# A two-block transformer kernel: the first projection block after norms n0 and n1 is issued by 128-row slices

## The chip, the cores and the metric

The kernel runs on one core of one Trainium2 chip. The metric is the device time of one execution in microseconds (us). Engines are named as in the profile: PE (TensorE matmul), PEld (its weight load), DVE (VectorE), ACT (ScalarE), POOL (GpSimd), SP (SyncE, which issues the weight loads).

## The reference, cut to what matters

Two blocks of two layers each run over 256 tokens of width 1024, beside 256 context rows. Only the norms of the first block and the projections that follow them are touched:

```
silu_c = silu(c); silu_cc = silu(c_ctx)
for i in range(2):                                  # layer 0: n0 and a_in, layer 1: n1 and b_in
    mod_x = silu_c @ w_mod[i] + b_mod[i]            # 3072 values: shift, scale, gate
    mod_c = silu_cc @ w_mod[i] + b_mod[i]
    hx = rms_norm(x, norm_g[i]) * (1.0 + sc_x) + sh_x
    hc = rms_norm(ctx, norm_g[i]) * (1.0 + sc_c) + sh_c
    # layer 0: hx @ a_w_in -> q, k, v, z; q and k are normed per head and rotated, then attention
    # layer 1: hx @ b_w_in -> q, k, v, z; neighbourhood attention
    x = x + g_x * yx; ctx = ctx + g_c * yc
```

After that come a dense layer pair and a mixture of experts, which the change does not touch.

## The kernel before, in words

Five engine programs are written out by hand; each engine runs its list in order, and semaphores are the only order between engines. `xs` holds the 2 x 256 rows (4 tiles of 128 tokens).

**Weights.** A unit is 512 rows x 512 columns of a weight (1 MB). SP loads units in a fixed order into the ring `raw` (3 places; the first six after these have places of their own, `first_raw_h` and `first_raw_q`). A whole unit is split on chip into a high part (`w_hi`, ACT, L844) and a low part (`w_lo`, DVE, L1244), each in a ring of 3. A raw place is free for SP's next load when `w_lo` is done. Units of `w_mod` are not split: PE multiplies them as they are (`mod_unit`, L2043).

**Products.** For one block of 512 columns, `half_group` takes rows 0-511 (half 0) or 512-1023 (half 1), in four chunks of 128 rows, and issues three products for each chunk (high x high, high x low, low x high; L2021 to L2023). A block has four groups, one for each of banks 0 to 3; a group is one tile of 128 tokens in a_in's first blocks and 128 output columns in b_in. The kernel before finishes group after group, within each half.

**Norm.** `norm_diag` makes diagonal matrices of the row factors. For each chunk c of 128 features, PE multiplies four tiles with the diagonals into bank 4 + c % 4 (L2073, `norm_chunks`): this transposes and scales. DVE (even c, L1374) or ACT (odd c, L898) applies gain and shift into `work`, ACT rounds to `h_hi` (L904), DVE subtracts to `h_lo` (L1358). From chunk 4 on PE waits until the `h_lo` of the chunk four before is done, before it takes the bank again.

**Modulation row in n0.** Gain and shift of chunks 4 to 7 come from `w_mod` units that PE multiplies into bank 7 in the middle of the first block (`mod_units(1, 0, 1)`). ACT copies the bank to `mod_row` (`keep_mod_row(1)`, L868), PE turns it (`turn_mod(1)`, L2056), DVE adds the bias (`add_mod_bias(1)`, L1286) and makes the gains. In ACT's and DVE's lists this, with the split of a_in's second unit, is the function `second_half`.

**After a_in's blocks 0 to 2** ACT empties each group (`evac_a`, L1057, to one of three `prob` places), DVE and POOL norm and rotate the heads (12 jobs j = 0 to 11, first instruction L1609), PE turns the result (`turn_qk`, L2382), and ACT copies it to `q_a` (L1075). ACT can empty group j only when job j - 3 has read its place (semaphore `a_qk_normed`), and takes up the copies to `q_a` only after all four groups of the block. In `turn_qk` the fourth job of a block needs the first one's copy, because three banks serve four jobs.

## Time and profile before

| | |
|---|---|
| median of 3 runs | 1863.91 us (1863.04 to 1865.94) |
| profiled execution, its own time | 1861.32 us |
| its span, first to last instruction | 1859.5 us |
| PE busy | 1734.7 us (93%) |
| DVE, ACT, POOL busy | 650.2, 531.0, 66.1 us |
| mean granted PE clock | 0.991 |

Busy times are sums over the span. An idle time of PE counts only where nothing makes up for it later. The stage of n0 and the first a_in block lies at 24 to 62 us from the span's start, the rest of a_in at 62 to 164 us, n1 and the first b_in block at 300 to 328 us.

### The profile page before, as it was taken

Reading aid. Unit: us, or ns where it says so; the run is one execution under the profiler, and the core shown is the slowest. Engines: PE = TensorE matmul, PEld = TensorE weight load, DVE = VectorE, ACT = ScalarE, POOL = GpSimd, SP = SyncE. Lnnn points to the kernel's source line nnn. Section 1 sums busy time; section 2 is a strip of 40 time slices with the busy share of each in tenths; the row PEclk is TensorE's granted clock in tenths of the full one; section 3 lists DMA queues with packets and bytes.
Section 4 is the critical chain, followed back from the end, with each engine's and each line's share of the span. In section 5 each row is a group of like instructions: output and inputs, shape, how many; then the busy total and the mean of one; then the engine's idle time right before and its main releaser. Section 6 shows DMA issues by size and latency. Waiting matters only on the chain.

```text
span 1859.5 us, 39347 instructions
## 1 busy us (share of the span) xinstructions
PE 1734.7 (93%) x17299; PEld 1107.8 (60%) x17299; DVE 650.2 (35%) x1122; ACT 531.0 (29%) x920; POOL 66.1 (4%) x64
## 2 busy tenths in 40 slices
PE   6999998999989989999988999999999999988886
PEld 3776667786668779998866454434435354423323
DVE  3664855235776765556664001010000100000001
ACT  3435834334555644334452000001000010000001
POOL 0120000011200000000001000000000000000000
PEclk9999999999999999999999999999999999999999
DMA  8362014754425735556539999999999999999996
GB/s 330 135 227 91 2 69 154 211 172 87 81 76 166 189 114 193 192 182 201 184 111 366 328 419 421 411 425 412 425 413 423 381 401 424 412 426 414 424 423 273
DMA packets 166930, 501.45 MB, mean 270 GB/s; under 512 B 27000, under 2 KB 54048, under 8 KB 150384
## 3 DMA queue, kind: packets, MB, share of 16 engines
q1 hardware_dynamic: 163824, 491.82, 70.6%
q0 software_dynamic: 1888, 6.62, 1.1%
q8 instruction: 136, 2.23, 0.5%
q10 hardware_dynamic: 1056, 0.57, 0.1%
q14 instruction: 26, 0.21, 0.0%
HBM read 496.84 MB, written 2.12 MB: 268 GB/s over the span
## 4 chain that ended last, share of the span: by engine, by line
PE 69%; issue 13%; DVE 6%; ACT 5%; DMA 4%; SPq 2%; POOL 1%; ACTq 0%; POOLq 0%; DVEq 0%
PE bank L2588 21%; PE bank L2021 10%; PE bank L2023 10%; PE bank L2022 10%; PE bank L2581 8%; DMA ring_t<-in_e_w 2%; PE bank L2180 2%; SPq L757 2%; ACT w_hi L844 1%; DVE w_lo L1244 1%; DMA ring_h<-in_e_w 1%; PE bank L2205 1%; PE bank L2219 1%; PE bank L2043 1%; PE bank L2534 1%
## 5 line engine op out<-in xcount | busy, mean ns | idle before, releaser
L1244 DVE TENSOR_TENSOR w_lo<-raw,w_hi 128x2048 fp32r<-128x2048 f32 x98 | 224.2, 2290 | 194.6 <-ACT w_hi L844 194.6
L2021 PE MATMUL bank<-h_hi,w_hi 128*128 128x256 f32 (+1 forms) x864 | 261.4, 303 | 4.4 <-DVE w_lo L1244 3.2
L2022 PE MATMUL bank<-h_lo,w_hi 128*128 128x256 f32 (+1 forms) x864 | 258.2, 299 | 0.0
L2023 PE MATMUL bank<-h_hi,w_lo 128*128 128x256 f32 (+1 forms) x864 | 258.2, 299 | 0.0
L844 ACT ACTIVATE w_hi<-raw 128x2048 fp32r<-128x2048 f32 x98 | 186.9, 1910 | 158.0 <-PE bank L2023 107.4
L2588 PE MATMUL bank<-ring_w,xe 128*32 128x512 f32 (+1 forms) x1920 | 187.6, 540 | 11.1 <-DMA ring_w<-in_e_w 11.1
L2021 PEld LDWEIGHTS bank<-h_hi,w_hi 128*128 128x128 f32 x864 | 165.4, 191 | 13.6 <-DVE w_lo L1244 5.2
L2022 PEld LDWEIGHTS bank<-h_lo,w_hi 128*128 128x128 f32 x864 | 165.5, 192 | 5.5 <-issue 0.2
L2023 PEld LDWEIGHTS bank<-h_hi,w_lo 128*128 128x128 f32 x864 | 165.3, 191 | 5.0
L1873 DVE TENSOR_TENSOR act_f<-act_s,bank 128x512 f32<-128x512 f32 (+1 forms) x40 | 22.7, 617 | 403.5 <-PE bank L2588 403.5
L2588 PEld LDWEIGHTS bank<-ring_w,xe 128*32 128x32 f32 x1920 | 60.9, 110 | 135.6 <-issue 105.2
L2588 PE MATMUL bank<-ring_h,xe 128*32 128x384 f32 (+1 forms) x1280 | 126.7, 541 | 5.3 <-DMA ring_h<-in_e_w 5.3
L1186 ACT ACTIVATE act_t<-bank 128x512 f32<-128x512 f32 (+1 forms) x40 | 19.2, 544 | 360.1 <-PE bank L2534 360.1
L2021 PE MATMUL bank<-w_hi,h_hi 128*128 128x512 f32 x288 | 115.2, 400 | 0.4 <-DVE h_lo L1358 0.4
L2023 PE MATMUL bank<-w_hi,h_lo 128*128 128x512 f32 x288 | 112.3, 390 | 0.0
L2022 PE MATMUL bank<-w_lo,h_hi 128*128 128x512 f32 x288 | 112.2, 390 | 0.0
L2588 PE MATMUL bank<-ring_t,xe 128*32 128x512 f32 (+1 forms) x960 | 96.0, 541 | 6.6 <-DMA ring_t<-in_e_w 5.9
L2588 PE MATMUL bank<-raw,xe 128*32 128x512 f32 (+1 forms) x960 | 94.9, 540 | 6.6 <-DMA raw<-in_e_w 6.6
L2588 PEld LDWEIGHTS bank<-ring_h,xe 128*32 128x32 f32 x1280 | 39.7, 110 | 81.9 <-issue 67.5
L2581 PE MATMUL bank<-ring_w,act_t 128*32 128x256 f32 x1440 | 80.8, 380 | 5.4 <-DMA ring_w<-in_e_w 5.4
L1179 ACT ACTIVATE act_s<-bank 128x512 f32<-128x512 f32 (+1 forms) x40 | 19.2, 543 | 223.9 <-PE bank L2588 223.9
L2581 PE MATMUL bank<-ring_h,act_t 128*32 128x256 f32 x1280 | 73.2, 381 | 1.6 <-DMA ring_h<-in_e_w 1.6
(344 smaller groups left out, 2165.2 us busy)
## 6 DMA issues: line engine op xcount, KB each, us to landing
ring_w<-in_e_w SPq DMA_DIRECT2D x72, 1024.0 KB, 16.3
ring_h<-in_e_w SPq DMA_DIRECT2D x64, 1024.0 KB, 17.5
ring_t<-in_e_w SPq DMA_DIRECT2D x48, 1024.0 KB, 17.2
raw<-in_e_w SPq DMA_DIRECT2D x40, 1024.0 KB, 17.7
ring_w<-in_e_w SPq DMA_DIRECT2D x48, 768.0 KB, 13.2
raw<-in_w SPq DMA_DIRECT2D x33, 1024.0 KB, 5.1
raw<-in_w_qkv SPq DMA_DIRECT2D x24, 1024.0 KB, 5.1
ring_h<-in_e_w SPq DMA_DIRECT2D x32, 768.0 KB, 16.7
```

The source lines that it names most:

```text
L757: sp.dma_start(dst, src).then_inc(x_landed[n % RING], 16)
L844: nc.scalar.activation(w_hi[:, split_slot(m), :], raw_unit(m), ACT.Copy).then_inc(hi_ready, 1)
L1179: ins = nc.scalar.activation(act_s[:, t, 0:width], bank[t][:, 0:width], ACT.Silu)
L1186: ins = nc.scalar.activation(hidden_place(p, t), bank[3 + t][:, 0:width], ACT.Copy)
L1244: nc.vector.tensor_tensor(w_lo[:, split_slot(m), :], raw_unit(m), w_hi[:, split_slot(m), :].bitcast(F32), ALU.subtract).then_inc(lo_ready, 1)
L1873: ins = nc.vector.tensor_tensor(act_f[:, t, 0:width], act_s[:, t, 0:width], bank[3 + t][:, 0:width], ALU.mult)
L2021: nc.tensor.matmul(out_, a_hi, b_hi, start=start, stop=False)
L2022: nc.tensor.matmul(out_, a_hi, b_lo, start=False, stop=False)
L2023: return nc.tensor.matmul(out_, a_lo, b_hi, start=False, stop=stop)
L2180: return nc.tensor.matmul(bank[b][part, c0:c0 + nk], query_operand(st, h, q0)[:, part], key_operand(st, h, k0, nk), start=start, stop=stop)
L2581: ins = nc.tensor.matmul(result_bank(t, last)[b * TILE:(b + 1) * TILE, :], turned_hidden(p, local, t), w[:, i * D + b * TOK:i * D + (b + 1 ...
L2588: ins = nc.tensor.matmul(bank[t if kind == 1 else 3 + t][g * TILE:(g + 1) * TILE, 0:width], xe[:, c, t * TILE:(t + 1) * TILE], w[:, g * wi ...
```

## The change

It edits n0 and n1 in five ways. PE issues the first block of a_in and of b_in by chunk (`first_products`): the products of one chunk into all four banks, then the next chunk, between the diagonal products. In half 0 all high x high products of a chunk come first and wait only for `h_hi` and `w_hi`. A diagonal product of chunk 4 and later waits until its bank is read, not until `h_lo` is done. In n0 the modulation units move ahead of the diagonals of chunk 3; since bank 7 is then no longer written before them, DVE clears it. On ACT `second_half` is called one chunk earlier, splits a_in's second unit ahead of the copy of the row, and splits the unit after that too; on DVE that extra unit is split inside the norm. In n1 the second b_in unit is split before the first chunk and the third one inside the norm.

```
-                    if midway and c == CH // 2:
+                    if midway and c == CH // 2 - 1:
                         midway()
...
             def second_half():
+                split(unit_at["a_in", 0, 1] + 1)
                 keep_mod_row(1)
-                split(unit_at["a_in", 0, 1] + 1)
+                split(beyond(unit_at["a_in", 0, 1], 1))
...
             norm_squares("n1", 4, lambda t: (sem("a_x_done"), 5 + t))
-            split(beyond(last_unit["a_out"], 2))
+            split(beyond(last_unit["a_out"], 3))
...
             def norm(st, tiles, scale, shift, read_before, midway=None, early=None):
                 if st != "n0":
                     norm_diag(st, tiles)
+                if st == "n1":
+                    split(beyond(last_unit["a_out"], 2))
...
                     if midway and c == CH // 2:
-                        rest(c - 1)
                         midway()
...
-                    if c and not (midway and c == CH // 2):
+                    if c:
                         rest(c - 1)
+                    if c == CH // 2:
+                        split(beyond(unit_at["a_in", 0, 1], 1) if st == "n0" else beyond(last_unit["a_out"], 3))
                 rest(CH - 1)
...
+            dve.wait_ge(sem("t5_copied"), 1)
+            nc.vector.memset(bank[7][:], 0.0).then_inc(sem("bank_7_cleared"), 1)
             norm_diag("n0", 4)
...
-                    if c >= 4:
-                        pe.wait_ge(*reached(st, "h_lo", c - 3))
+                    if c >= 4 and c % 2:
+                        pe.wait_ge(sem("h_full_odd"), CH // 2 * (st == "n1") + c // 2 - 1)
+                    elif c >= 4:
+                        pe.wait_ge(*reached(st, "h_full", c // 2 - 1))
...
+            def first_products(name, st, half, c, parts=(0, 1, 2)):
...
+                if half:
+                    pe.wait_ge(lo_ready, splits_before(m + 1))
+                    pe.wait_ge(*reached(st, "h_lo", k + 1))
+                    for i in range(4):
+                        for part in range(3):
+                            ins = one(part, i)
+                        if c == 3:
+                            ins.then_inc(product, 1)
+                    return
+                for part in parts:
+                    if part == 0:
+                        pe.wait_ge(hi_ready, splits_before(m + 1))
+                        pe.wait_ge(*reached(st, "h_hi", k + 1))
+                    if part == 1:
+                        pe.wait_ge(lo_ready, splits_before(m + 1))
+                    if part == 2:
+                        pe.wait_ge(*reached(st, "h_lo", k + 1))
+                    for i in range(4):
...
+                        ins = one(part, i)
+                if c == 3:
+                    ins.then_inc(w_used, 1)
...
-            norm_chunks("n0", 4, range(CH - 1))
-            for i in range(4):
-                half_group("a_in", 0, 0, i, ("rows", i), None, "n0" if i == 0 else None)
-                if i == 0:
-                    mod_units(*mods_between["a_in", 0])
-                if i == 1:
-                    turn_mod(1)
+            norm_chunks("n0", 4, range(3))
+            first_products("a_in", "n0", 0, 0)
+            pe.wait_ge(sem("bank_7_cleared"), 1)
+            mod_units(*mods_between["a_in", 0])
+            first_products("a_in", "n0", 0, 1, (0, 1))
+            turn_mod(1)
+            first_products("a_in", "n0", 0, 1, (2,))
             pe.wait_ge(sem("mod_ready"), 2)
-            norm_chunks("n0", 4, [CH - 1])
-            for i in range(4):
-                half_group("a_in", 0, 1, i, ("rows", i), None, "n0" if i == 0 else None)
+            norm_chunks("n0", 4, [3, 4])
+            first_products("a_in", "n0", 0, 2)
+            norm_chunks("n0", 4, [5])
+            first_products("a_in", "n0", 0, 3)
+            norm_chunks("n0", 4, [6, 7])
+            for c in range(4):
+                first_products("a_in", "n0", 1, c)
...
-            norm("n1", 4)
+            pe.wait_ge(*reached("n1", "diag", 4))
+            norm_chunks("n1", 4, range(4))
+            for c in range(4):
+                norm_chunks("n1", 4, [c + 4])
+                first_products("b_in", "n1", 0, c)
+            for c in range(4):
+                first_products("b_in", "n1", 1, c)
```

Three places show how the lists move. On ACT in n0, before, the copy of the modulation row (L868) stood after the odd chunk 3 (bank 7) and ahead of the split of a_in's second unit:

```order
L904 ACTIVATE h_hi<-work 128x512 [waits h_full]
L898 ACTIVATE work<-bank7,mod,gain 128x256 [waits h_lo,gain_ready,transposed]
L898 ACTIVATE work<-bank7,mod,gain 128x256
L904 ACTIVATE h_hi<-work 128x512 [waits h_full_odd]
L868 ACTIVATE mod_row<-bank7 128x512 [waits mod_turned,w_used]
L844 ACTIVATE w_hi<-raw 128x2048 [waits weights_landed_0]
```

The same place in the changed kernel (`weights_landed_0` is the landing of a_in's second unit, `weights_landed_1` that of its third):

```order
L904 ACTIVATE h_hi<-work 128x512 [waits h_full]
L844 ACTIVATE w_hi<-raw 128x2048 [waits weights_landed_0]
L868 ACTIVATE mod_row<-bank7 128x512 [waits mod_turned,w_used]
L844 ACTIVATE w_hi<-raw 128x2048 [waits weights_landed_1]
L898 ACTIVATE work<-bank7,mod,gain 128x256 [waits h_lo,gain_ready,transposed]
L898 ACTIVATE work<-bank7,mod,gain 128x256
```

The copy now stands behind the split, and so behind the landing that the split waits for. On PE in the first half of a_in's first block, the turning of that row (L2056, bank 7) stood between the products of group 1 and of group 2; twelve products (group 1) lay between the modulation units and it:

```order
L2021 MATMUL bank1<-w_hi,h_hi 128x512
L2022 MATMUL bank1<-w_lo,h_hi 128x512
L2023 MATMUL bank1<-w_hi,h_lo 128x512
L2056 MATMUL bank7<-route,mod_row 128x4 [waits mod_row_ready]
L2056 MATMUL bank7<-route,mod_row 128x4 x3
L2021 MATMUL bank2<-w_hi,h_hi 128x512
L2022 MATMUL bank2<-w_lo,h_hi 128x512
```

The same place in the changed kernel (product lines are L2153 now, the turning is L2061, the diagonals are L2080); eight products lie between the modulation units and the turning, and the low x high products of the chunk and the diagonals of chunk 3 behind it:

```order
L2153 MATMUL bank0<-w_lo,h_hi 128x512 [waits w_lo_ready]
L2153 MATMUL bank1<-w_lo,h_hi 128x512
L2153 MATMUL bank2<-w_lo,h_hi 128x512
L2153 MATMUL bank3<-w_lo,h_hi 128x512
L2061 MATMUL bank7<-route,mod_row 128x4 [waits mod_row_ready]
L2061 MATMUL bank7<-route,mod_row 128x4 x3
L2153 MATMUL bank0<-w_hi,h_lo 128x512 [waits h_lo]
L2153 MATMUL bank1<-w_hi,h_lo 128x512
L2153 MATMUL bank2<-w_hi,h_lo 128x512
L2153 MATMUL bank3<-w_hi,h_lo 128x512
L2080 MATMUL bank7<-diag,xs 128x128 [waits mod_ready]
```

What follows the turning is four products and then diagonals that wait for DVE's `mod_ready`. At the end of the same block on PE, before, group 2 (bank 2) ended with its last chunk, and all of group 3 (bank 3) followed:

```order
L2021 MATMUL bank2<-w_hi,h_hi 128x512
L2022 MATMUL bank2<-w_lo,h_hi 128x512
L2023 MATMUL bank2<-w_hi,h_lo 128x512
L2021 MATMUL bank2<-w_hi,h_hi 128x512
L2022 MATMUL bank2<-w_lo,h_hi 128x512
L2023 MATMUL bank2<-w_hi,h_lo 128x512
L2021 MATMUL bank3<-w_hi,h_hi 128x512
L2022 MATMUL bank3<-w_lo,h_hi 128x512
```

In the changed kernel the last chunk of the block goes into all four banks; the third row of each bank ends its group:

```order
L2153 MATMUL bank0<-w_hi,h_hi 128x512 [waits h_lo,w_lo_ready]
L2153 MATMUL bank0<-w_lo,h_hi 128x512
L2153 MATMUL bank0<-w_hi,h_lo 128x512
L2153 MATMUL bank1<-w_hi,h_hi 128x512
L2153 MATMUL bank1<-w_lo,h_hi 128x512
L2153 MATMUL bank1<-w_hi,h_lo 128x512
L2153 MATMUL bank2<-w_hi,h_hi 128x512
L2153 MATMUL bank2<-w_lo,h_hi 128x512
L2153 MATMUL bank2<-w_hi,h_lo 128x512
L2153 MATMUL bank3<-w_hi,h_hi 128x512
L2153 MATMUL bank3<-w_lo,h_hi 128x512
L2153 MATMUL bank3<-w_hi,h_lo 128x512
```

The end of group 0 has moved from twelve products behind the start of half 1 to three products into the last chunk, 39 products behind that start.

## Rows read from the trace of the kernel before

**Rows 1.** The page: busy time, share of the span and instructions of each engine.
```profile
PE 1734.7 (93%) x17299; PEld 1107.8 (60%) x17299; DVE 650.2 (35%) x1122; ACT 531.0 (29%) x920; POOL 66.1 (4%) x64
```

**Rows 2.** One window: stretch, length, busy time of each engine, granted clock, DMA.
```profile
61.50:100.00 38.50, 38.50 (x194) 29.41 (x194) 27.41 (x46) 11.38 (x13) 8.18 (x5) 1.00 0.48 171
```

**Rows 3.** Timeline of PE, n0 and a_in's first block: start, length, instructions, idle before.
```profile
24.59 3.81 PE L2073 MATMUL bank<-diag,xs 128*128 128x128 f32 x32 [0.46 <-DVE diag L1312]
...
36.12 3.62 PE L2043 MATMUL bank<-first_raw_q,silu_c 128*4 128x512 f32 x32
...
42.55 0.95 PE L2056 MATMUL bank<-route,mod_row 128*128 128x4 f32 x8
...
48.89 1.05 PE L2073 MATMUL bank<-diag,xs 128*128 128x128 f32 x8
49.70 0.47 PE L2021 MATMUL bank<-w_hi,h_hi 128*128 128x512 f32 x1
...
52.45 0.50 PE L2021 MATMUL bank<-w_hi,h_hi 128*128 128x512 f32 x1 [0.42 <-DVE h_lo L1358]
...
61.52 1.90 PE L2043 MATMUL bank<-raw,silu_c 128*4 128x512 f32 x16
```

**Rows 4.** Waits of PE from 0 to 160 us: total, times, longest.
```profile
PE bank L2073 <- DVE h_lo L1358: 1.8, 2, 1.3
```

**Rows 5.** SP's load issues in n0 (timeline), each with its landing (DMA view).
```profile
20.82 2.52 SPq L721 DMA_DIRECT2D first_raw_q<-in_w_mod  x1
first_raw_q<-in_w_mod SPq DMA_DIRECT2D x1, 1024.0 KB, 14.0
23.38 2.53 SPq L721 DMA_DIRECT2D raw<-in_a_w_in  x1
raw<-in_a_w_in SPq DMA_DIRECT2D x1, 1024.0 KB, 14.8
```

**Rows 6.** Timeline of ACT and DVE around the modulation row and the first job.
```profile
39.81 0.60 ACT L868 ACTIVATE mod_row<-bank 128x512 f32<-128x512 f32 x1 [6.68 <-PE bank L2043]
40.30 1.91 ACT L844 ACTIVATE w_hi<-raw 128x2048 fp32r<-128x2048 f32 x1
42.24 2.29 DVE L1244 TENSOR_TENSOR w_lo<-raw,w_hi 128x2048 fp32r<-128x2048 f32 x1 [8.39 <-ACT w_hi L844]
44.45 0.23 DVE L1286 TENSOR_TENSOR mod<-bank,vec_t 128x8 f32<-128x8 f32 x2
55.79 0.69 DVE L1609 TENSOR_TENSOR prob_t<-prob 128x512 f32<-128x512 f32 x1
```

**Rows 7.** Windows and timeline: granted clock and PE's idle time at two other places.
```profile
301.00:305.50 4.50, 2.93 (x14) 2.96 (x15) 1.64 (x6) 1.00 (x1) 0.52 (x1) 0.50 0.65 216
542.40:545.70 3.30, 3.23 (x15) 3.21 (x16) 3.12 (x8) 2.53 (x5) 0.00 (x0) 0.50 0.00 0
542.47 1.94 PE L2090 MATMUL bank<-ident,xs 128*128 128x128 f32 x8 [2.05 <-DVE h_lo L1318]
```

**Rows 8.** Timeline of ACT and PE at the first `turn_qk`.
```profile
86.59 0.60 ACT L1057 ACTIVATE prob<-bank 128x512 f32<-128x512 f32 x1 [3.28 <-DVE work L1615]
87.16 2.06 PE L2382 MATMUL bank<-ident,z_a 128*128 128x128 f32 x16
87.85 2.07 ACT L1075 ACTIVATE q_a<-bank 128x512 f32<-128x512 f32 x4
```

**Rows 9.** n1: PE's and DVE's timeline, and PE's waits from 240 to 460 us.
```profile
302.57 5.84 PE L2073 MATMUL bank<-diag,xs 128*128 128x128 f32 x32 [5.01 <-DVE diag L1312]
308.58 1.16 PE L2073 MATMUL bank<-diag,xs 128*128 128x128 f32 x8 [0.17 <-DVE h_lo L1358]
304.73 0.99 DVE L1374 TENSOR_SCALAR work<-bank,gain,mod 128x256 f32<-128x256 f32 x2 [2.31 <-PE bank L2073]
PE bank L2073 <- DVE h_lo L1358: 1.2, 3, 0.5
PE bank L2043 <- DMA raw<-in_w_mod: 0.8, 1, 0.8
```

More of the change, by code:

```diff
@@ L1654, in _ @@
             residual("a_out", "a", 4, lambda t: t // TT)
-            norm("n1", 4, lambda c, w: gain[:, 1, c, w:w + 1], lambda c, w: mod[:, 1, c, w:w + 1], last_unit["a_out"], None,
-                 lambda: split(beyond(last_unit["a_out"], 2)))
+            norm("n1", 4, lambda c, w: gain[:, 1, c, w:w + 1], lambda c, w: mod[:, 1, c, w:w + 1], last_unit["a_out"])
             for pos in range(7):
@@ L2075, in norm_chunks @@
                     last.then_inc(stage_sem["transposed"], 1)
-            def norm(st, tiles):
-                pe.wait_ge(*reached(st, "diag", tiles))
-                norm_chunks(st, tiles, range(CH))
-                pe.wait_ge(*reached(st, "h_lo", CH // 2))
             def late_norm(st):
@@ L2136, in half_group, with one @@
                 elif i == blocks_of[name][pos] - 1:
+                    ins.then_inc(w_used, 1)
+            def first_products(name, st, half, c, parts=(0, 1, 2)):
+                m, k = step_unit(name, 0, half), 4 * half + c
+                hi, lo = unit_view(w_hi, m, 4), unit_view(w_lo, m, 4)
+                g0 = group_at[name]
+                def one(part, i):
+                    h = h_lo if part == 2 else h_hi
+                    w = lo if part == 1 else hi
+                    own = slice(i * P, (i + 1) * P)
+                    start, stop = (half, c, part) == (0, 0, 0), (half, c, part) == (1, 3, 2)
+                    if name == "a_in":
+                        return nc.tensor.matmul(bank[i][:], h[:, k, own], w[:, c, :], start=start, stop=stop)
+                    return nc.tensor.matmul(bank[i][:, 0:TOK], w[:, c, own], h[:, k, 0:TOK], start=start, stop=stop)
+                if half:
[16 more added lines that the diff above has]
+                    for i in range(4):
+                        if c + part == 0 and g0:
+                            pe.wait_ge(emptied[emptied_by(g0 + i - 4)[0]], emptied_by(g0 + i - 4)[1])
+                        ins = one(part, i)
+                if c == 3:
                     ins.then_inc(w_used, 1)
@@ L2409, in after_b_in @@
                     spread_gates(0, 4)
+            after_b_in(0)
             linear("b_in", 7, lambda pos: (cols(TOK), cols(TOK), cols(2 * TOK), cols(2 * TOK), cols(TOK), cols(TOK), rows(4))[pos],
-                   after_b_in, "n1")
+                   after_b_in, begin=1)
             attention_b()
```

## The prediction

> **What bounds the kernel now.** The page first: PE is busy for 93% of the span, and every product loads its own weights, as many PEld as PE instructions [rows 1]. So what counts is where PE stands still, and whether later work makes up for it. Then the stretch behind the first a_in block, by windows: PE is busy for all of its 38.50 us [rows 2]. A shift of PE's list ahead of it is handed on whole; I take the same for b_in, from the 93%.
>
> In n0 PE's timeline is to be read for starts [rows 3]: diagonals from 24.59, modulation units at 36.12, the turning of the row at 42.55, the late diagonals of chunk 7 at 48.89, the end of the block at 61.52. PE's waits there are few: 1.8 us for `h_lo`, twice [rows 4], and 0.42 us once [rows 3]. That is what the change can take out of n0. In n1 it is 1.2 us in three waits, and 0.8 us for a load of `w_mod` behind the block [rows 9].
>
> The reader is to see one thing more, in two places. ACT's copy of the modulation row at 39.81 had waited for nothing but PE (6.68 us idle), and the split of a_in's second unit came right behind it at 40.30 [rows 6]. And the first `turn_qk` has no slack: PE begins at 87.16, ACT's copies at 87.85, because ACT had waited 3.28 us for DVE before it could empty the last group at 86.59 [rows 8].
>
> **The change, part by part.**
>
> *n0 up to the turning.* Diagonals of chunks 0 to 2, the first chunk's products and the modulation units move ahead. The last of those units is issued at 20.82 and lands 14.0 later, at 34.8 [rows 5]; one of the four takes 3.62/4 = 0.9 [rows 3], so they end at 35.7, against 39.7 before. Eight products at 0.23 (39 products from 52.45 to 61.52 [rows 3]) bring PE to 37.6. Then it waits for the row. ACT now splits a_in's second unit first, and that unit is issued at 23.38 and lands 14.8 later, at 38.2 [rows 5]. Split 1.91, copy 0.60 [rows 6]: the row is there at about 40.7, a little later than before (40.4), and PE has idled 3.1 us. Queued behind the copy on ACT are the third unit's split and chunk 3; nobody but PE waits for them yet.
>
> PE turns the row (0.8 to 0.95 [rows 3], to 41.5) and does four products, to 42.4. Chunk 3's diagonals need `mod_ready`. DVE has `w_lo` first, 2.29 from 40.1, then the bias, 0.23 [rows 6]: 42.65.
>
> *n0 from there.* PE's list holds five chunks of diagonals at 0.81 (48.89 to 49.70 [rows 3]) and 72 products at 0.2326: 4.05 + 16.75 = 20.8. DVE's and ACT's chain runs ahead of it: chunk 4's diagonals end at 44.3, then come gain and shift (0.99 [rows 9]), one `h_lo` of a 128x512 tile (0.69 as the like row of that shape [rows 6]), the extra `w_lo` (2.29) and chunk 4's `h_lo` (0.69), 49.0, and PE asks for it 24 products and three chunks later, at 52.3. The end is 63.4, against 61.52. **Term 1: +1.9 us.** The bounds: if the row were no wait at all, PE would go on at 37.6, the turning and DVE's `w_lo` from 38 would release it near 40.3, and the block would end at about 61.1 (-0.4); if every diagonal chunk cost the 1.05 of its own length, 64.6 (+3.1).
>
> DVE clears bank 7 before n0; an operation of a whole bank's width takes 0.69 [rows 6], so the cost lies between 0 and 0.7. What follows in DVE's list waits for ACT's squares of all four tiles, which hide it, so 0. Products that go round the four banks cost what they cost now, since each loads its weights anyway [rows 1].
>
> *The clock in n0.* In n1, after 5.01 us without PE work, the granted clock stood at 0.50, which is 1.2 GHz [rows 7, 9]; at 542 it fell in a gap of 2.05 us [rows 7]. The waits of n0 before, 1.3 at most [rows 4], were followed by no fall. The new gap of 3.1 lies between those two that fell, so I take a fall. Its price by rows: 32 diagonal records took 5.84 in n1 and 3.81 in n0 [rows 3, 9], 2.0 more. Here the turning and four products (0.8 + 0.93) double, and 0.25 of that hides in the wait for DVE. **Term 2: +1.5 us**, between 0 and 2.0.
>
> *The end of the block.* Before, group 0 ended twelve products into half 1 and DVE's first job started at 55.79 [rows 6], 5.7 us ahead of PE's end. Now all four groups end inside the last chunk. With the end at 63.4, group 0 ends 9 products before it, at 61.3; ACT empties it in 0.6, and job 0 starts at about 62.15, 6.4 later than before while PE is only 1.9 later. From job 0 to the moment when ACT can empty the block's last group is a chain of DVE and POOL alone: 55.79 to 86.59, 30.8 us, with the same operations in the changed list. So that moment comes at 92.95, ACT's copy of the gate row follows, and the first copy to `q_a` is done 1.26 + 2.07/4 behind it [rows 8], at 94.7. PE wants that copy before the block's fourth set of transposes: three sets after 87.16 (2.06 for four sets) is 88.7, plus 1.9 is 90.6. Behind PE's wait is all of the third a_in block. **Term 3: +4.2 us.** It is relative to PE's end, so a later end does not shrink it. Bounds: 0 if DVE had time in hand that the rows hide, 4.4 by the starts alone. The 3.28 us for which ACT waited on DVE there before speak for the upper one.
>
> PE then stands still for some 3 to 4 us once more, with 1 us of it likely for a `w_mod` load, since that load's raw place is freed by the same late DVE chain. The clock may fall again, 0 to 1.7 by the argument of term 2. **Term 4: +0.8 us**, the middle.
>
> *n1.* The second unit's `w_lo` moves ahead of the first chunk, where DVE stood idle for 2.31 us [rows 9]; it costs 2.29, so nothing. The third one lands inside the norm, but PE now has chunk products to do meanwhile, and its list (diagonals 4 to 7, 96 products) is longer than DVE's chain. The three waits of 1.2 us go, and each restart with them: eight records after a wait take 1.16 [rows 9], eight in a stream 0.81 apart [rows 3], 0.35 three times. The `w_mod` load that PE waited 0.8 us for is issued earlier, since its raw place is free when the third unit's `w_lo` is done, and that moves from behind the norm to inside it. Sum 1.2 + 1.05 + 0.8 = 3.0 at most, 0 at least if the `w_lo` inside the norm holds up PE; I take 2.6. **Term 5: -2.6 us.** The 5.01 us ahead of n1 and the slow diagonals behind it stay.
>
> **Sum.** 1.9 + 1.5 + 4.2 + 0.8 - 2.6 = +5.8. The profiled execution took 1861.3 us, so 1867.1 for its like; the median of the runs is 1863.9, 2.6 above it, so 1869.7 for a median. The latter is my number.
>
> **The rivals.**
>
> *The first `turn_qk` does not wait* (the other side). If DVE's chain can make up the 4.4 us that it starts later, terms 3 and 4 go: 1.9 + 1.5 - 2.6 = +0.8, 1864.7. It decides at ACT's 86.59. For it: POOL's roots lie inside the chain, and I have not priced them apart. Against it: ACT waited 3.28 us for that chain already, and nothing in the change shortens it. Chance 0.14.
>
> *The row comes early.* If the second a_in unit landed by 35.7, the row would cost nothing and n0 would end at -0.4, without the first fall of the clock: -0.4 + 4.2 + 0.8 - 2.6 = +2.0, 1865.9. The landing row says 38.2. Chance 0.10.
>
> *No fall of the clock in either gap*: 1.9 + 4.2 - 2.6 = +3.5, 1867.4. For it, 1.3 us was harmless. Chance 0.13.
>
> *Both gaps bring the low clock in full*: 1.9 + 1.5 + 4.2 + 1.7 - 2.6 = +6.7, 1870.6. The row at 542 with its 2.05 us speaks for it. The Trainium skill (TensorE: Matmul & The Clock Gate, HAM oscillation — how this bites in real kernels) warns that waits between bursts of matmuls throw PE back to the slow clock, each time anew; by that the change, which turns scattered short waits into two longer ones, pays twice. The trace agrees as far as the two gaps named. Chance 0.20.
>
> *n1 brings nothing*, because the `w_lo` inside the norm holds `h_lo` of chunk 4 back: +8.4, 1872.3. Against it, PE now asks for that `h_lo` only after all diagonals and half of the block's products, 48 of 96. Chance 0.08.
>
> The forecast itself has 0.28; the remaining 0.07 is a gain that I don't see, mostly a chain that is shorter than its rows.
>
> **Chances and range.** A measurement of this kernel tells about 0.2%, 3.7 us, from no change. Slower by more: the forecast, both falls, n1 without gain, and half of "no fall", whose +3.5 lies at the border, 0.28 + 0.20 + 0.08 + 0.07 = 0.63. Faster: the unseen 0.07. Same: the rest, 0.30. The range reaches from the lower rivals to n1 without gain: 1864.3 to 1873.0; the forecast's own is 1867 to 1871.5.
>
> **What would show it.** In the changed kernel's timeline: PE idle for about 3 us ahead of the turning of the row, ended by ACT's copy, which starts right behind the split of a_in's second unit at about 40; the granted clock at 0.50 for a stretch there; the end of the block (the next modulation units) near 63.5 to 65; DVE's first job less than 2 us ahead of that; in `turn_qk` PE idle for about 4 us with ACT's copy to `q_a` as releaser; in n1 no waits of PE for `h_lo`, and the block some 2.6 us shorter. The prediction is wrong if the copy of the row comes at 36, or if ACT empties the second block's last group without waiting for DVE.

## The result, and the profile after

The changed kernel takes 1866.78 us at the median, the kernel before 1861.93 us beside it: 4.85 us slower, ratio 1.0025 with a 95% interval of 1.0019 to 1.0032. The median of 1863.91 us from which the forecast was worked out was 2.0 us above the median of the kernel's twenty runs; against this baseline the sum of +5.8 us was 0.95 too high. The profiled execution has a span of 1863.9 us, 4.4 longer than before. The busy times of [rows 1] say nothing of it: on the page after, PE is busy for 1736.7 us (1734.7 before), with the same 17299 instructions.

The way to find 4.4 us in 1860 is to compare when PE starts the same instruction in both traces. The changed kernel's timeline of PE, at the places of [rows 3, 8, 9] (start, length, instructions, idle before):

```profile
35.92 1.04 PE L2048 MATMUL bank<-first_raw_q,silu_c 128*4 128x512 f32 x8 [1.93 <-DMA first_raw_q<-in_w_mod]
...
40.74 1.05 PE L2061 MATMUL bank<-route,mod_row 128*128 128x4 f32 x8 [1.73 <-ACT mod_row L868]
...
42.74 2.05 PE L2080 MATMUL bank<-diag,xs 128*128 128x128 f32 x16
...
63.88 1.90 PE L2048 MATMUL bank<-raw,silu_c 128*4 128x512 f32 x16
...
89.44 1.04 PE L2048 MATMUL bank<-raw,silu_c 128*4 128x512 f32 x8 [0.70 <-DMA raw<-in_w_mod]
...
95.11 1.09 PE L2427 MATMUL bank<-ident,z_a 128*128 128x128 f32 x4 [3.17 <-ACT q_a L1076]
...
118.93 1.90 PE L2048 MATMUL bank<-raw,silu_c 128*4 128x512 f32 x16
...
310.31 6.10 PE L2080 MATMUL bank<-diag,xs 128*128 128x128 f32 x40 [5.01 <-DVE diag L1313]
...
330.51 1.90 PE L2048 MATMUL bank<-raw,silu_c 128*4 128x512 f32 x16
332.34 0.38 PE L2026 MATMUL bank<-h_hi,w_hi 128*128 128x256 f32 x1
```

The kernel before at the same places that were not shown yet, and DVE's third `w_lo` of n1 (timeline):

```profile
110.95 1.90 PE L2043 MATMUL bank<-raw,silu_c 128*4 128x512 f32 x16
...
319.19 2.29 DVE L1244 TENSOR_TENSOR w_lo<-raw,w_hi 128x2048 fp32r<-128x2048 f32 x1 [1.11 <-ACT w_hi L844]
...
327.28 1.04 PE L2043 MATMUL bank<-raw,silu_c 128*4 128x512 f32 x8 [0.83 <-DMA raw<-in_w_mod]
328.25 0.38 PE L2021 MATMUL bank<-h_hi,w_hi 128*128 128x256 f32 x1
```

So the changed kernel is later by 2.36 us at the end of a_in's first block (63.88 against 61.52), by 7.98 at the end of the third (118.93 against 110.95), by 7.74 at n1's first diagonals (310.31 against 302.57), and by only 4.09 where b_in's second block begins (332.34 against 328.25); after that little moves. Two losses, one gain. ACT and DVE in the same trace (timeline), with [rows 6, 8] as their counterparts:

```profile
38.30 1.91 ACT L844 ACTIVATE w_hi<-raw 128x2048 fp32r<-128x2048 f32 x1 [6.79 <-DMA raw<-in_a_w_in]
40.12 0.58 ACT L868 ACTIVATE mod_row<-bank 128x512 f32<-128x512 f32 x1
...
62.58 0.69 DVE L1615 TENSOR_TENSOR prob_t<-prob 128x512 f32<-128x512 f32 x1 [6.29 <-ACT prob L1058]
...
93.39 0.60 ACT L1058 ACTIVATE prob<-bank 128x512 f32<-128x512 f32 x1 [4.29 <-DVE work L1621]
...
319.06 2.29 DVE L1245 TENSOR_TENSOR w_lo<-raw,w_hi 128x2048 fp32r<-128x2048 f32 x1
```

DVE's first job starts 6.8 us later than in [rows 6], the block's end only 2.36 later; the difference is 4.4. From this job to the moment when ACT can empty the second block's last group it takes 30.8 us (62.58 to 93.39), as it did before (55.79 to 86.59), so the delay arrives whole, and PE waits for 0.70 and 3.17 us, ahead of the first `turn_qk` and inside it. The granted clock (windows; the last columns are clock, DMA share and GB/s) stayed up in n0 and fell behind that stall:

```profile
34.00:46.00 12.00, 8.35 (x50) 6.12 (x51) 3.79 (x8) 6.04 (x7) 0.00 (x0) 1.00 0.85 313
94.80:98.10 3.30, 3.00 (x9) 2.57 (x10) 3.27 (x4) 1.74 (x4) 0.00 (x0) 0.50 0.00 0
```

### The profile page after: what moved, and what is told of

The parts are those of the page before. It is cut to its first block, busy times and chain, and to the rows that moved or that the text cites. A ratio compares the mean times of both kernels' runs of the same rounds, so it can differ in the third digit from the quotient of the medians.

```text
span 1863.9 us, 39359 instructions
## 1 busy us (share of the span) xinstructions
PE 1736.7 (93%) x17299; PEld 1105.8 (59%) x17299; DVE 650.4 (35%) x1123; ACT 530.9 (28%) x920; POOL 66.4 (4%) x64
## 3 DMA queue, kind: packets, MB, share of 16 engines
HBM read 496.84 MB, written 2.12 MB: 268 GB/s over the span
## 4 chain that ended last, share of the span: by engine, by line
PE 70%; issue 12%; DVE 5%; ACT 4%; DMA 4%; SPq 2%; POOL 1%; POOLq 0%; ACTq 0%; DVEq 0%
PE bank L2641 21%; PE bank L2026 10%; PE bank L2027 9%; PE bank L2028 9%; PE bank L2634 9%; DMA ring_t<-in_e_w 2%; PE bank L2221 2%; ACT w_hi L844 1%; DMA ring_h<-in_e_w 1%; SPq L721 1%; SPq L757 1%; DVE w_lo L1245 1%; PE bank L2246 1%; PE bank L2260 1%; PE bank L2153 1%
## 5 line engine op out<-in xcount | busy, mean ns | idle before, releaser
L2026 PE MATMUL bank<-h_hi,w_hi 128*128 128x256 f32 (+1 forms) x832 | 252.6, 304 | 5.0 <-DVE w_lo L1245 3.2
L2028 PE MATMUL bank<-h_hi,w_lo 128*128 128x256 f32 (+1 forms) x832 | 249.6, 300 | 0.0
L2027 PE MATMUL bank<-h_lo,w_hi 128*128 128x256 f32 (+1 forms) x832 | 249.5, 300 | 0.0
L2026 PEld LDWEIGHTS bank<-h_hi,w_hi 128*128 128x128 f32 x832 | 159.6, 192 | 14.2 <-DVE w_lo L1245 5.8
L2027 PEld LDWEIGHTS bank<-h_lo,w_hi 128*128 128x128 f32 x832 | 159.7, 192 | 5.5 <-issue 0.2
L2028 PEld LDWEIGHTS bank<-h_hi,w_lo 128*128 128x128 f32 x832 | 159.5, 192 | 5.1
L2026 PE MATMUL bank<-w_hi,h_hi 128*128 128x512 f32 x256 | 102.7, 401 | 0.0
L2027 PE MATMUL bank<-w_lo,h_hi 128*128 128x512 f32 x256 | 100.2, 392 | 0.0
L2028 PE MATMUL bank<-w_hi,h_lo 128*128 128x512 f32 x256 | 100.1, 391 | 0.0
```

The costliest lines, as they stand in the source:

```text
L2026: nc.tensor.matmul(out_, a_hi, b_hi, start=start, stop=False)
L2027: nc.tensor.matmul(out_, a_hi, b_lo, start=False, stop=False)
L2028: return nc.tensor.matmul(out_, a_lo, b_hi, start=False, stop=stop)
```

## The experiments

Each is compared with the kernel before on its own chip (medians; the ratio is that of the kernel to the one before).

| kernel | us | before, us | ratio, 95% |
|---|---|---|---|
| n0 of the change only | 1870.48 | 1862.37 | 1.0043 (1.0030 to 1.0056) |
| n1 of the change only | 1859.80 | 1862.37 | 0.9984 (0.9976 to 0.9993) |
| the same again | 1859.62 | 1861.73 | 0.9986 (0.9976 to 0.9996) |
| before, second half chunk by chunk | 1866.95 | 1860.94 | 1.0028 (1.0019 to 1.0037) |
| change, second half bank by bank | 1862.31 | 1862.37 | 0.9999 (0.9990 to 1.0009) |
| change, row copied first | 1864.52 | 1862.37 | 1.0007 (0.9997 to 1.0018) |
| the change again | 1866.66 | 1860.94 | 1.0030 (1.0018 to 1.0042) |
| before, n1's splits only | 1858.67 | 1860.94 | 0.9989 (0.9980 to 0.9999) |
| before, n1's slices only | 1862.78 | 1861.73 | 1.0006 (0.9993 to 1.0018) |
| change, both repairs | 1858.09 | 1860.94 | 0.9983 (0.9973 to 0.9994) |
| the same again | 1858.46 | 1861.73 | 0.9979 (0.9968 to 0.9989) |
| both repairs, products ahead of the last load | 1856.80 | 1861.73 | 0.9971 (0.9960 to 0.9982) |

**The two norms apart.** The theory was the prediction's sum (a loss in n0, a gain in n1), the rivals that n1 brings nothing, or that later stretches give the loss back. Each kernel is the changed one with the other norm put back to the code before; for the first that is

```
-                split(unit_at["a_in", 0, 1] + 1)
                 keep_mod_row(1)
-                split(beyond(unit_at["a_in", 0, 1], 1))
+                split(unit_at["a_in", 0, 1] + 1)
...
-            norm_chunks("n0", 4, range(3))
-            first_products("a_in", "n0", 0, 0)
+            norm_chunks("n0", 4, range(CH - 1))
+            for i in range(4):
+                half_group("a_in", 0, 0, i, ("rows", i), None, "n0" if i == 0 else None)
...
```

> Norm n0 as in the kernel before, norm n1 as in the changed kernel. Term 5 of the prediction said -2.6 us for n1 alone; by the two traces the gap between their shifts ahead of n1 (+7.74 us) and behind its first block (+4.09 us) makes it -3.65. So 1.4 to 2.0 per mille faster than before: -2.6 to -3.7 us, with no wait for h_lo inside n1. Rival: part of the -3.65 is only where the fall of the clock lies (low for 6.83 us in the trace of before, for 3.41 in that of the changed kernel, so up to 1.7 us); then the gain here is -1.9 and the low stretch in n1 is again near 6.8 us. Rival 2: n1 brings nothing, 0 (within 0.5 us of before).

> Norm n0 as in the changed kernel, norm n1 as in the kernel before. If the losses are all made ahead of the third a_in block (in the changed kernel's trace its modulation units start 7.98 us later than before) and nothing gives them back, this is 7.5 to 8.2 us slower than before. Rival: later stretches (loads that PE waits for in attention or in n1) give part back, so 5 to 6.5 us slower; then the first diagonals of n1 come by less than 7.5 later than in the trace of before.

Measured: n1 alone 2.6 us faster by medians (0.16%, 3.0 us), n0 alone 8.1 slower (0.43%). They add up to the change within their intervals: 8.0 - 3.0 = 5.0 us by the ratios, against 4.85. Nothing later gives the loss back: in n0 alone the first diagonals of n1 start at 310.65, 8.08 us later than before, and the time is as much longer.

From n1's first diagonals to b_in's second block PE takes 25.68 us before, 22.03 in the changed kernel, 22.64 in n1 alone and 24.99 in n0 alone, whose n1 is that of before. So some of the 3.65 us between the first two traces is not the change's. What differs is the granted clock (third column from the right) in the first 7 us of the stretch. By windows, in this order, and behind them the second block's first product in the last two kernels (timeline):

```profile
302.57:309.57 7.00, 6.83 (x40) 6.62 (x40) 4.73 (x7) 2.19 (x4) 0.00 (x0) 0.70 0.29 87
310.31:317.31 7.00, 7.00 (x49) 7.00 (x50) 5.93 (x8) 4.60 (x8) 0.00 (x0) 0.79 0.66 236
303.46:310.46 7.00, 7.00 (x44) 7.00 (x45) 5.68 (x8) 4.38 (x7) 0.00 (x0) 0.70 0.71 240
310.65:317.65 7.00, 6.23 (x40) 6.02 (x40) 4.73 (x7) 2.17 (x4) 0.00 (x0) 0.79 0.23 79
...
326.10 0.38 PE L2024 MATMUL bank<-h_hi,w_hi 128*128 128x256 f32 x1
...
335.64 0.39 PE L2025 MATMUL bank<-h_hi,w_hi 128*128 128x256 f32 x1
```

At a granted clock of 0.70 the gain is 25.68 - 22.64 = 3.04 us, at 0.79 it is 24.99 - 22.03 = 2.96.

> The old n0 with the new n1 once more, beside the two kernels with the repaired n0 on one chip: 2.5 to 3.2 us under before. It is what these have to beat.

Measured 2.1 us faster by medians, less than expected, and 2.6 by the ratio, as expected. That stretch takes 22.13 us with the same code as the 22.64; its first 7 us have a granted clock of 0.78 here and 0.70 there.

**The stall of the turning, made alone.** Into the kernel before, only the order of PE's second half:

```
-            for i in range(4):
-                half_group("a_in", 0, 1, i, ("rows", i), None, "n0" if i == 0 else None)
+            for c in range(4):
+                pe.wait_ge(*reached("n0", "h_lo", 4 + c + 1))
+                for i in range(4):
...
+                    if c == 3:
+                        ins.then_inc(product, 1)
```

> The kernel before; only the second half of a_in's first block goes chunk by chunk round the four banks, as in the changed kernel, so bank 0 is ready 27 products (6.1 us) later and the end of the block moves by no more than the 0.42 us of one h_lo wait. Theory (term 3 comes from this order alone): DVE's first job starts near 60.1 instead of 55.79, the block still ends at 61.1 to 61.5, PE then waits 3.5 to 4.2 us in the first turning of q and k for ACT's copy to q_a and up to 0.8 us for a load of w_mod ahead of it, and the kernel is 3.5 to 5.5 us slower than before (the upper end if the granted clock falls there). Rival: the stall needs the later end of the block too, then under 1.5 us slower.

Its timeline:

```profile
60.53 0.69 DVE L1609 TENSOR_TENSOR prob_t<-prob 128x512 f32<-128x512 f32 x1 [3.70 <-ACT prob L1057]
...
61.84 1.90 PE L2043 MATMUL bank<-raw,silu_c 128*4 128x512 f32 x16
...
87.52 1.04 PE L2043 MATMUL bank<-raw,silu_c 128*4 128x512 f32 x8 [0.83 <-DMA raw<-in_w_mod]
...
91.34 0.60 ACT L1057 ACTIVATE prob<-bank 128x512 f32<-128x512 f32 x1 [4.29 <-DVE work L1615]
...
93.06 1.09 PE L2390 MATMUL bank<-ident,z_a 128*128 128x128 f32 x4 [3.04 <-ACT q_a L1075]
```

Measured 6.0 us slower by medians, 5.2 by the ratio. The block ends 0.32 us later than before and DVE's first job starts 4.7 later. (The 0.32 is not the order's: the first 32 diagonals took 5.44 us in this execution, 3.81 in [rows 3], and PE was 1.04 late at the modulation units.) From the first job to ACT's last group it is 30.8 us once more (60.53 to 91.34). The two waits are 3.87 in all, the same as in the changed kernel. The order of 48 products, with no work added, makes the whole stall.

**The same stall, taken out.** Into the changed kernel, chunks 1 to 3 of the second half bank by bank:

```
-            for c in range(4):
-                first_products("a_in", "n0", 1, c)
+            first_products("a_in", "n0", 1, 0)
+            for i in range(4):
+                for c in range(1, 4):
...
+                    ins = three(bank[i][:], h_hi[:, 4 + c, own], h_lo[:, 4 + c, own], hi[:, c, :], lo[:, c, :], False, c == 3)
+                ins.then_inc(product, 1)
```

> The changed kernel; only the order of the second half of a_in's first block on PE differs: its first chunk goes round the four banks as before this edit, the other three chunks go bank by bank, so bank 0 is ready 18 products (4.2 us) earlier, while the end of the block and the number of products stay. Theory (terms 3 and 4: the stall of the first turning of q and k comes from DVE's first job, which starts when bank 0 is ready): job 0 starts near 58.4 instead of 62.58, PE's wait for q_a (3.17 us) and its 0.70 us for w_mod fall to 0.5 in all, the clock does not fall there, and the kernel is 4.5 to 5.6 us faster than the changed kernel: about 0.5 us faster to 0.5 us slower than before. Rival: the stall has another cause (POOL's roots, or the loads behind), PE still waits 3 us and the gain is under 1.5 us.

Its timeline:

```profile
58.85 0.69 DVE L1615 TENSOR_TENSOR prob_t<-prob 128x512 f32<-128x512 f32 x1 [2.21 <-ACT prob L1058]
...
88.05 1.90 PE L2048 MATMUL bank<-raw,silu_c 128*4 128x512 f32 x16
89.88 2.14 PE L2439 MATMUL bank<-ident,z_a 128*128 128x128 f32 x16
```

The sixteen transposes run through, no wait stands ahead of them, and the kernel is level with the one before; against the changed kernel's ratio of 1.0025 that is 0.26%, 4.8 us. DVE's first job starts 3.7 us earlier (58.85 against 62.58), though the block ends no sooner (64.23, by the timeline of PE). With the reverse experiment this settles terms 3 and 4.

**The row first.** Into the changed kernel:

```
             def second_half():
-                split(unit_at["a_in", 0, 1] + 1)
                 keep_mod_row(1)
+                split(unit_at["a_in", 0, 1] + 1)
                 split(beyond(unit_at["a_in", 0, 1], 1))
```

and on DVE `add_mod_bias(1)` ahead of the same unit's split.

> The changed kernel; only ACT's copy of the modulation row goes ahead of the split of a_in's second unit, and on DVE the bias of that row ahead of the same unit's w_lo. Theory (term 1: PE's wait ahead of the turning, 1.73 us, is made by the split that stands in front of the copy): the copy starts near 37.0, PE's wait ahead of the turning goes, the diagonals of chunks 3 and 4 start near 40.2 instead of 42.74, the block ends 1.7 to 2.5 us earlier (61.4 to 62.2), and the kernel is as much faster than the changed one, 5.2 to 6.2 us slower than the kernel with the old n0 and the new n1. The stall of 3.2 us in the turning of q and k stays, since it is relative to the end of the block. Rival: DVE's w_lo and chunk 4 hold PE anyway, the wait only moves to a later diagonal and the gain is under 0.7 us.

Its timeline, and two windows, in and behind the turning:

```profile
32.06 3.64 PE L2048 MATMUL bank<-first_raw_q,silu_c 128*4 128x512 f32 x32
...
37.58 0.95 PE L2061 MATMUL bank<-route,mod_row 128*128 128x4 f32 x8
...
60.42 1.90 PE L2048 MATMUL bank<-raw,silu_c 128*4 128x512 f32 x16
...
91.65 0.63 PE L2427 MATMUL bank<-ident,z_a 128*128 128x128 f32 x4 [3.10 <-ACT q_a L1076]
...
114.03 1.90 PE L2048 MATMUL bank<-raw,silu_c 128*4 128x512 f32 x16
```

```profile
90.00:95.00 5.00, 3.35 (x17) 2.86 (x18) 4.93 (x9) 2.98 (x6) 0.00 (x0) 1.00 0.00 0
95.00:100.00 5.00, 5.00 (x24) 4.14 (x23) 3.15 (x9) 0.69 (x1) 1.64 (x1) 1.00 0.92 319
```

The wait for the row is gone and the time 0.18% below the changed kernel's, 3.3 us by the ratios. Their intervals all but touch (1.0018 and 1.0019), so it isn't shown that this is more than the 1.7 to 2.5 expected. In this execution the last modulation load was no wait either: the 32 matmuls of the four units run through, the last unit from 34.8 (32.06 and three quarters of 3.64). The profiled execution took 1860.72 us, while the median is 1864.52, so the block's early end at 60.42 need not be the usual one. The stall of 3.10 stayed, but the clock did not fall behind it: from the end of the first block to that of the third it takes 53.61 us, against 49.43 in the kernel before and 55.0 to 55.2 in the four traces that have the stall and a fall (the changed kernel twice, n0 alone, the order alone). **The stall alone makes 4.2 us, a fall there 1.4 us more.**

**The change once more**, unaltered:

> The changed kernel once more, unaltered, to see what differs between two of its profiles. The instructions, the waits for DVE and ACT and the ends of PE's idle gaps should agree within 0.3 us up to the first turning of q and k. Theory: whether the granted clock falls in the gaps of n0 (none in the first trace of the changed kernel, one in two experiments with the same n0) and of the turning (fell in the changed kernel, not in an experiment with a gap of 3.10 us), and for how long it is low in n1 (3.4 to 6.8 us), is not set by the gap's length alone, so at least one of these differs here; a fall in n0 costs under 0.5 us, since it lies beside the wait for the row. Rival: the program sets it; then all three are as in the first trace. In time 4 to 6 us slower than before.

Its timeline and windows:

```profile
36.04 1.04 PE L2048 MATMUL bank<-first_raw_q,silu_c 128*4 128x512 f32 x8 [2.05 <-DMA first_raw_q<-in_w_mod]
...
40.96 1.06 PE L2061 MATMUL bank<-route,mod_row 128*128 128x4 f32 x8 [0.29 <-ACT mod_row L868]
...
64.07 1.90 PE L2048 MATMUL bank<-raw,silu_c 128*4 128x512 f32 x16
...
95.28 1.08 PE L2427 MATMUL bank<-ident,z_a 128*128 128x128 f32 x4 [3.10 <-ACT q_a L1076]
```

```profile
34.00:46.00 12.00, 9.67 (x50) 7.00 (x51) 3.58 (x7) 5.96 (x6) 0.00 (x0) 0.86 0.84 312
95.00:100.00 5.00, 4.72 (x17) 3.98 (x18) 4.35 (x5) 1.71 (x4) 0.47 (x1) 0.66 0.12 19
```

Same program, and this time the clock did fall in n0, behind the wait for the load. The eight products there took 3.65 us, against 2.12 in the first trace, but the wait for the row shrank from 1.73 to 0.29, and the block ended 0.19 us later than without a fall. So the fall is not fixed by the program, and in the changed kernel it costs almost nothing in n0, because ACT is late anyway.

**The two halves of n1.** Splits alone (DVE's `w_lo` and ACT's split placed as in the change, PE's order as before), and slices alone (the reverse):

```
+                if st == "n1":
+                    split(beyond(last_unit["a_out"], 2))
...
+                    if st == "n1" and c == CH // 2:
+                        split(beyond(last_unit["a_out"], 3))
```

> The kernel before; in n1 only the splits of the weights are moved and added as in the changed kernel (ACT's third split ahead of the norm, DVE's second w_lo ahead of the first chunk, its third behind the fifth), PE's order is that of before: all diagonals first, then the block's products. Theory (the 3.0 us of n1 come from PE having products to do beside DVE's chain): the gain is mostly absent: the three short waits for h_lo (1.2 us) shrink, but the w_lo of 2.29 us inside the norm holds back the h_lo for which PE waits ahead of chunk 7 or the products, a wait of 1 to 2.3 us appears, the 0.8 us for w_mod go; together -1 to +1 us against before. Rival: the splits alone bring the gain, 2.5 to 3.5 us faster than before.

```profile
302.43:309.43 7.00, 7.00 (x45) 6.91 (x46) 5.88 (x8) 4.59 (x8) 0.00 (x0) 0.73 0.66 235
...
326.23 0.38 PE L2024 MATMUL bank<-h_hi,w_hi 128*128 128x256 f32 x1
```

> The kernel before; in n1 only PE's order is that of the changed kernel (first block's products by chunk between the diagonals, waits on the bank alone), the splits stay where they were. The other half of the pair with the splits alone, which brought -2.2 us by medians and -1.9 us by the trace from the first diagonal to the next block. Theory (two separate gains that add up to the -3.0 of both): the three waits for h_lo go, the 0.8 us for w_mod stay, and from the first diagonal to the next block it takes 1.1 to 2.0 us less than in before; the time is 1 to 2 us under before. Rival: each alone gets nearly all of it, since both remove the same waits: 2.5 to 3.0 us less, with no wait for w_mod.

```profile
302.72:309.72 7.00, 7.00 (x45) 7.00 (x46) 4.74 (x7) 2.19 (x4) 0.00 (x0) 0.71 0.32 102
...
319.88 4.49 DVE L1244 TENSOR_TENSOR w_lo<-raw,w_hi 128x2048 fp32r<-128x2048 f32 x2 [1.11 <-ACT w_hi L844]
...
327.19 1.89 PE L2043 MATMUL bank<-raw,silu_c 128*4 128x512 f32 x8 [2.71 <-DMA raw<-in_w_mod]
329.01 0.58 PE L2021 MATMUL bank<-h_hi,w_hi 128*128 128x256 f32 x1
...
327.00:331.00 4.00, 3.81 (x18) 2.10 (x19) 0.00 (x0) 0.91 (x1) 0.00 (x0) 0.57 1.04 400
```

(The first fence is of the splits alone, the second of the slices alone; rows with two times at their start are windows, the others timeline.) The theory missed in both. The splits alone are 2.3 us faster by medians, 2.0 by the ratio (expected: between 1 faster and 1 slower; the rival said 2.5 to 3.5), the slices alone not faster at all (expected: 1 to 2 us; the rival said 2.5 to 3.0). With the slices PE is done with its products sooner, and then waits 2.71 us for a load that lands at 327.19, 24.5 us behind the first diagonals (302.72); in the kernel before it landed at 327.28, 24.7 behind them. Behind this one long wait the clock fell as well (0.57 from 327 to 331): the eight matmuls take 1.89 us there, 1.04 before. The load goes into the raw place that the third unit's `w_lo` frees; that `w_lo` starts at 319.19 before and at 319.88 here. In the changed kernel it has started by 319.06 of a trace that is 7.7 us later, and PE does not wait. From first diagonal to second block, at much the same granted clock over the first 7 us (0.70 to 0.73): 25.68 before, 26.29 with slices, of which the fall behind the load makes 0.85, 23.80 with splits, 22.64 with both. By the trace the slices add 1.2 us to the splits; the times don't tell the splits alone (0.9989) from both (0.9984 and 0.9986).

**Both repairs together**, the row first and the second half bank by bank:

> The changed kernel with both repairs: the copy of the modulation row ahead of the split of a_in's second unit (and its bias ahead of that w_lo), and the second half of a_in's first block bank by bank behind its first chunk. Theory: the block ends near 60.4 (1.1 us ahead of before), the first turning of q and k waits for at most 0.5 us, n1 brings its 3.0 us: 3.0 to 4.5 us faster than before, and 0.4 to 1.9 us faster than the kernel with the old n0 and the new n1. Rival: with PE 3.5 us earlier the second half waits for h_lo of chunks 6 and 7 (1 to 2 us) and the n0 of the change is worth nothing over the old one: -2.6 us or slower.

Measured 2.9 us faster than before by medians, 3.2 by the ratio, at the lower edge of what was expected. The first block ended at 62.09, not at 60.4: PE waited 1.68 us for the last modulation load, which in the run with the row first alone it did not. The rival's wait for `h_lo` in the second half is not in the trace. So this was no better than the old n0 with the new n1, within what the intervals tell.

> The kernel with both repairs once more: 2.5 to 3.5 us under before, and within 1 us of the old n0 with the new n1. If PE's wait for the last modulation load is the 1.68 us of its first trace again, the end of the block is near 61 to 62; in the kernel with the row copy first alone that wait was nil and the block ended at 60.42.

Measured 3.3 us faster. Its timeline, in n0:

```profile
36.18 1.48 PE L2048 MATMUL bank<-first_raw_q,silu_c 128*4 128x512 f32 x8 [2.09 <-DMA first_raw_q<-in_w_mod]
...
40.67 0.95 PE L2061 MATMUL bank<-route,mod_row 128*128 128x4 f32 x8
...
63.53 1.90 PE L2048 MATMUL bank<-raw,silu_c 128*4 128x512 f32 x16
```

The clock fell behind the load here, and with no wait for the row to hide it the block ended 1.44 us later than in this kernel's first trace (63.53 against 62.09). There the clock had been low earlier, at the first diagonals (0.83 from 24 to 34 us by windows), where the wait for the load hid it. Both profiled executions (1862.41 and 1860.47 us) are slower than their medians.

**Products ahead of the last load.** To the kernel with both repairs:

```
-            mod_units(*mods_between["a_in", 0])
-            first_products("a_in", "n0", 0, 1, (0, 1))
-            turn_mod(1)
-            first_products("a_in", "n0", 0, 1, (2,))
+            q, *which = mods_between["a_in", 0]
+            units = [(s, half) for s in which for half in range(2)]
+            for s, half in units[:-1]:
+                mod_unit(q, s, half)
+            first_products("a_in", "n0", 0, 1, (0, 1))
+            mod_unit(q, *units[-1])
+            first_products("a_in", "n0", 0, 1, (2,))
+            turn_mod(1)
```

> As the kernel with both repairs (row copy first, second half bank by bank); on PE the eight products of a_in's chunk 1 go ahead of the last modulation unit, whose load PE waited 1.68 us for there, and the four others ahead of the turning. Theory (the new n0 loses what it gains to this load, since PE reaches the unit before it has landed): PE's wait ahead of that unit falls from 1.7 to 0.3 us or less, a short wait for ACT's copy of at most 0.4 us may appear ahead of the turning, the block ends 1.0 to 1.8 us earlier than in that kernel, and the time is 3.8 to 5.0 us under before. Rival: behind the turning it is DVE's chain (bias, gains, chunk 4) that holds PE; then the block ends as before, within 0.5 us, and the time is that of the kernel with both repairs, -2.5 to -3.2.

Its timeline:

```profile
36.18 1.04 PE L2048 MATMUL bank<-first_raw_q,silu_c 128*4 128x512 f32 x8
...
60.60 1.90 PE L2048 MATMUL bank<-raw,silu_c 128*4 128x512 f32 x16
```

The load is no longer waited for, the block ends at 60.60, and the kernel is 4.9 us faster than before, by the ratio 0.29%. It beats the kernel before and the changed one. On the same chip it is 2.8 us ahead of the old n0 with the new n1 by medians, with intervals that just overlap, and 1.7 ahead of the kernel with both repairs, well inside the intervals; that gain is seen in the trace and not shown by the times.

## Why the prediction was right, step by step

The direction and nearly the size were right: +4.85 us against a sum of +5.8. The measured 1866.78 us lies inside the stated range and just under the forecast's own, since the baseline was 2.0 us too high; for the same reason the rival without any fall (1867.4) is nearer as a time, though not as a difference. That the sum is no further off is partly luck, since errors of opposite sign met. To the end of n0's block terms 1 and 2 said +3.4 and the traces +2.4 to 2.6; from there to the end of the third block terms 3 and 4 said +5.0 and the traces +5.6.

- **Term 1, end of n0's block, +1.9:** measured +2.36. ACT's split from 38.30 and the copy from 40.12 came as worked out, and so did the late diagonals (42.74, forecast 42.65). From there to the end PE's list took 21.1 us, not 20.8. The one wait of 3.1 us that I had put ahead of the turning was two, 1.93 and 1.73.
- **Term 2, the fall in n0, +1.5:** the step that failed. I took one gap of 3.1 us ahead of the turning and a fall behind it. The last load landed at 35.9, not at 34.8, so PE stood still twice. The fall came in some executions and not in others (in three of the four traces with this row and these products), and where it came it lay between the two gaps, beside the wait for the row: +0.2 us in the changed kernel. The price was right, 1.44 us, but is only paid where nothing hides it, as in the kernel with both repairs. I had charged it as if it lay behind the last wait.
- **Term 3, the turning, +4.2:** 4.2 from the first block's end to the third's (53.61 against 49.43, with no fall), 3.87 of it waits, by the mechanism given, shown by making it alone and by taking it out. DVE's first job came at 62.58, forecast 62.15. The chain from it to ACT's last group took the 30.8 us that I had read before, so 4.4 us of late start came out as nearly as much.
- **Term 4, second fall, +0.8:** 1.4 us where it falls, and it fell in four of the five profiles that have this stall. I had halved it for not knowing. The Trainium skill (TensorE: Matmul & The Clock Gate, HAM oscillation — how this bites in real kernels) tells of waits between bursts of matmuls that bring the slow clock back each time. For this gap it was nearer than my half, by four to one. At the two shorter gaps of n0 one trace of the changed kernel shows 1.00 throughout.
- **Term 5, n1, -2.6:** -3.0 and -2.6 us in two runs by the ratio, -3.0 in the traces at like clock. The size is right, the working was not. I counted the three waits for `h_lo` with their restarts (2.25 us) as time on the path, and the load as 0.8 us behind it. They stood beside the load: without them and with the load where it was, the block ended hardly sooner (25.4 us against 25.7, the fall behind the load taken off). The gain begins with the moved `w_lo`: the second ahead of the norm, which I had booked as nothing, and the third inside it, which frees the load's place and which I had booked as worth 0.8 us. The two were moved together, so what each brings is not shown.

Of the rivals, a `turn_qk` without a wait, an early row and an n1 without gain are refuted by these runs. Both falls were seen in the second trace of the changed kernel, only the later one in its first, and neither in the kernel with the row first; so these were no alternatives for a median. Nor did the two cost what that rival charged: the fall in n0 was all but hidden.

What stays open is why the last modulation load lands at least 1.4 us apart between executions (PE took it at 34.8 without a wait in one, and at 36.18 after one in another), and what decides whether the clock falls.

## What to carry to other kernels

When the order of products changes, look at when the *first* group is ready, not only at the end of the block: a chain on other engines hangs on it, and here it cost more (4.2 us, and 1.4 where the clock fell) than the block itself lost (2.4). A wait inside a block is worth only what is left when the next thing that block ends on, here a load, is taken away too; so change the buffer's release first, and PE's order after it. Work that does not need a late load goes ahead of it: in the one trace of that kernel neither the load nor the clock behind it was on the path.

## What the hardware did that I had not expected

Gaps of the same length did and did not bring the low clock. Ahead of the last transposes of the first `turn_qk` PE stood still for 3.10 us in two executions: at the end of one the clock's mean over 5 us is 0.66, in the other it is 1.00 in both windows. In n0 gaps of 1.93 and 1.73 us left it at 1.00, and in the same program one of 2.05 us came with 0.86 over 12 us. In four of the fourteen traces it was low at n0's first diagonals (0.83 from 24 to 34 us), where the others show 1.00. A fall costs about 1.4 us each here, if the work behind the gap is not waiting anyway, so one profile of a kernel is not enough to price a microsecond: n1's stretch alone took 23.55 and 22.26 us in the two traces of the kernel with both repairs.
